# A wait on all earlier PSUM evacuations at the entry of every layer of a two-block transformer kernel

**Profiler page.** The page is one execution under the profiler, slowest core; times in us unless marked ns, Lnnn a source line. Parts: engine busy times, 40 slices in busy tenths (PEclk is TensorE's granted clock), DMA queues, the critical chain, the costliest instruction groups (busy, mean ns, idle before and its releaser), DMA issues.

```text
span 3243.6 us, 47832 instructions
## 1 busy us (share of the span) xinstructions
PE 3054.0 (94%) x20862; PEld 2823.4 (87%) x20862; DVE 1722.7 (53%) x1448; ACT 1267.7 (39%) x1116; POOL 163.9 (5%) x107
## 2 busy tenths in 40 slices
PE   5889899799999999899999999999987999999998
PEld 4888887699889997689998888999977998899887
DVE  6866776685434444544356774333645444444444
ACT  2323334344334443335343333443333443344433
POOL 0011110000000000000113330000000000000000
PEclk8888999899999999999999999999998999999999
DMA  9987667596556655545440004555544555555553
GB/s 351 339 285 248 232 212 270 176 334 224 182 188 187 183 182 179 182 156 171 154 160 8 5 1 143 181 181 194 179 154 135 182 181 183 192 183 181 170 194 117
DMA packets 300423, 596.75 MB, mean 184 GB/s; under 512 B 12128, under 2 KB 17760, under 8 KB 299744
## 3 DMA queue, kind: packets, MB, share of 16 engines
q1 hardware_dynamic: 298976, 590.35, 54.6%
q10 hardware_dynamic: 1280, 3.93, 0.5%
HBM read 584.03 MB, written 6.29 MB: 182 GB/s over the span
## 4 chain that ended last, share of the span: by engine, by line
PE 84%; DVE 7%; DMA 3%; ACT 3%; issue 2%; POOL 1%; SPq 0%; ACTq 0%; DVEq 0%
PE ps L2137 31%; PE ps L2097 24%; PE ps L2602 9%; PE ps L2493 3%; PE ps L2230 3%; PE ps L2245 2%; DVE wL L1264 2%; PE ps L2720 2%; DMA swap_q<-proj 2%; PE ps L2206 2%; DVE ada_acc L1388 1%; ACT wH L742 1%; DMA ada<-w_ada 1%; PE ps L2172 1%; POOL proj L1973 1%
## 5 line engine op out<-in xcount | busy, mean ns | idle before, releaser
L1264 DVE TENSOR_TENSOR wL<-raw,wH 128x2048 fp32r<-128x2048 f32 x436 | 1006.5, 2309 | 1246.1 <-ACT wH L742 1245.4
L742 ACT ACTIVATE wH<-raw 128x2048 fp32r<-128x2048 f32 x436 | 834.2, 1914 | 1342.8 <-PE ps L2137 540.1
L2137 PE MATMUL ps<-actH,wH 128*128 128x256 f32 x2816 | 802.0, 285 | 17.1 <-issue 7.8
L2137 PE MATMUL ps<-actL,wH 128*128 128x256 f32 x2816 | 800.2, 284 | 0.0
L2137 PE MATMUL ps<-actH,wL 128*128 128x256 f32 x2816 | 800.0, 284 | 0.0
L2137 PEld LDWEIGHTS ps<-actH,wH 128*128 128x128 f32 x2816 | 543.7, 193 | 20.7 <-issue 14.8
L2137 PEld LDWEIGHTS ps<-actL,wH 128*128 128x128 f32 x2816 | 543.9, 193 | 0.3 <-issue 0.2
L2137 PEld LDWEIGHTS ps<-actH,wL 128*128 128x128 f32 x2816 | 543.7, 193 | 0.0
L2097 PE MATMUL ps<-wH,hidH 128*128 128x512 f32 x1024 | 407.1, 398 | 1.1 <-DVE wL L1264 1.1
L2097 PE MATMUL ps<-wH,hidL 128*128 128x512 f32 x1024 | 406.1, 397 | 0.0
L2097 PE MATMUL ps<-wL,hidH 128*128 128x512 f32 x1024 | 406.1, 397 | 0.0
(11 more groups left out here) (395 smaller groups left out, 3877.3 us busy)
## 6 DMA issues: line engine op xcount, KB each, us to landing
raw<-w_in SPq DMA_DIRECT2D x96, 1024.0 KB, 5.2
ada<-w_ada SPq DMA_DIRECT2D x80, 1024.0 KB, 8.3
raw<-w_up SPq DMA_DIRECT2D x64, 1024.0 KB, 5.3
raw<-w_down SPq DMA_DIRECT2D x64, 1024.0 KB, 5.1
raw<-w_mlp_up SPq DMA_DIRECT2D x64, 1024.0 KB, 5.4
raw<-w_mlp_down SPq DMA_DIRECT2D x64, 1024.0 KB, 5.0
raw<-w_gates SPq DMA_DIRECT2D x48, 1024.0 KB, 5.1
raw<-w_o SPq DMA_DIRECT2D x16, 1024.0 KB, 6.6
```

The costliest lines, as they stand in the source:

```text
L742: nc.scalar.activation(wH[:, s % SPLIT if L[name]["spg"] > 1 else r % SPLIT, :, :], raw[:, slot, :, :], ACT.Copy).then_inc(wh_ready, 1)
L1264: nc.vector.tensor_tensor(wL[:, b, :, :], raw[:, slot, :, :], wH[:, b, :, :].bitcast(F32), ALU.subtract).then_inc(wl_ready, 1)
L2137: ins = nc.tensor.matmul(out, w[:, b, k, cols], v[:, kk, :], start=(kk == 0 and j == 0 and n % 2 == 0), stop=(kk == STEP_K * spg - 1 and j ...
```

**Old kernel.**

| | before |
|---|---|
| median of 3 runs | 3245.37 us (3244.99 to 3247.21) |
| profiled execution, its own time | 3245.37 us |
| span in the profile | 3243.6 us |
| PE busy | 3054.0 us, 94% of the span |
| PEld (weight load, overlaps PE) | 2823.4 us, 87% |
| DVE busy | 1722.7 us, 53% |
| ACT busy | 1267.7 us, 39% |
| chain that ended last: PE, DVE, DMA, ACT | 84%, 7%, 3%, 3% |
| granted TensorE clock, mean | 0.964 |

**Task.**

```python
# block 1
mod = silu(c) @ w_ada + b_ada                       # 2048 -> 6 * 2048
h = modulate(rms_norm(x), shift_m, scale_m)
o = mixers(h @ w_in) @ w_o                          # sparse and block attention
x = x + gate_m * rms_norm(o)
h = modulate(rms_norm(x), shift_f, scale_f)
f = square(relu(h @ w_up)) @ w_down                 # 2048 -> 8192 -> 2048
x = x + gate_f * rms_norm(f)
# block 2
u = rms_norm(x)
m = sum(sigmoid(gates) * (y_b @ w_branch_b) for three branches)   # two attentions and RWKV-7
x = x + rms_norm(m @ w_out)
hdn = square(relu(rms_norm(x) @ w_mlp_up))
x = x + rms_norm(hdn @ w_mlp_down)
```

**Modification.** At the entry of every layer that goes through the two helpers, TensorE now waits until all groups of all earlier layers have been evacuated. The same wait, which stood in front of `w_out2` alone, is taken out there and comes from the helper instead.

```diff
@@ def layer_t(name, xH, xL, arrives=None, rows=None):
                 spg = L[name]["spg"]
 
+                pe.wait_ge(evacuated, 2 + L[name]["g0"])
+
                 def body(i, r):
 
                     pe.wait_ge(evacuated, grp(name, i, r) + 1)
@@ def layer(name, xH, xL, arrives=None, turn=None, opening=None):
 
                 spg = L[name]["spg"]
+
+                pe.wait_ge(evacuated, 2 + L[name]["g0"])
 
                 def body(i, r):
 
                     pe.wait_ge(evacuated, grp(name, i, r) + 1)
@@
             over_groups(pe, "branch", 1, branch)
-            pe.wait_ge(evacuated, 2 + L["w_out2"]["g0"])
             layer_t("w_out2", actH, actL, None, (2, diag_a))
```

**Effect.** Run time went up by 0.97%.

The changed kernel takes 3277.32 us (median of 5 runs, 3275.85 to 3282.36) against 3245.37 us before (5 runs, 3244.99 to 3248.34): a ratio of 1.0097, 95% interval 1.0085 to 1.0109. It is slower, as forecast, but by 32 us where 18.4 us were forecast, and it lies above the range that ended at 3268 us. The profiled execution has a span of 3272.6 us, 29.0 us more than the one before.

A forecast was written before the change was run, and what follows sets the result against it. The prediction took TensorE to set the pace where the change acts. Six entries at about 3.07 us cost 18.4 us, nothing is removed, and added to 3245.4 us this gives 3264 us, range 3260 to 3268 us.

The forecast's parts named there:

- What bounds, and where the wait bites: TensorE sets the pace; the new wait costs time at six entries: down_0, up_1, down_1, down2_0, up2_1, down2_1.
- The length of a pause: At each of six entries TensorE waits for ScalarE's split and evacuation: about 3.07 us each, 18.4 us in all.
- 0.14 us from the release to the first matmul: At a paying entry, a released matmul was taken to follow its releaser by 0.14 us (1221.11 to 1221.25).
- That nothing comes back: Little returns: splits follow TensorE's steps, and PE is busy 184.11 of 187.00 us in the stretch of down_1.
- So I expect no change of clock: The granted clock is 1.00 over down_1's stretch despite its one long pause, so the new pauses leave it unchanged.
- the work on coefficient rows in down_1: Taken as TensorE's one long pause in that stretch, started by TensorE itself and moving along, with the clock at 1.00.

**Why the prediction was half right: the pauses were as forecast, the clock was not.**

- **What bounds, and where the wait bites: right.** TensorE sets the pace in the feed-forward layers, and the new wait holds it back at the entries of exactly six layers, the feed-forward layers that take over from another one (down_0, up_1 and down_1 of the first network, down2_0, up2_1 and down2_1 of the second). In the trace after, TensorE's waits on the two ScalarE instructions that copy a layer's last accumulators out of PSUM are new: 11.9 us at four entries and 5.9 us at two.
- **The length of a pause: right.** The forecast was 3.07 us an entry, 18.4 us in all; the distance between two entries grew by 2.96 us for the pause, 17.8 us in all. The forecast took 0.14 us from the release to the first matmul, read off a release by VectorE; here, behind ScalarE, it was 0.05 us. With the pauses filled by matmuls that nothing uses, so that the clock did not fall, the kernel took 1.0056 times the time before (1.0043 to 1.0069), which is 18.2 us. That it meets the forecast so closely is in part luck: the rows of that kernel give 19.5 us, pauses of 2.96 us and first steps 0.3 us longer than before.
- **That nothing comes back: right.** Outside the pauses, the first steps behind them and one other stretch, the whole span gave back 0.9 us.
- **"So I expect no change of clock": wrong, and this is the step that failed.** The change took 32 us (29.0 us between the two traces, 10.6 us more than forecast), and the main cause of what was missing is that TensorE's clock falls behind the pause. In the layer down_0, after 2.97 us without work, the matmuls soon start 0.43 us apart instead of 0.23, at a granted clock of 0.50, the lower of its two levels (1.2 and 2.4 GHz). The first step (the matmuls of one weight block) takes 7.5 us instead of 5.6 to 5.8. At five of the six entries the first step is 1.6 to 1.8 us longer, 9.1 us with the sixth, down_1, whose clock stayed at 1.00 and whose first step grew by 0.26 us. Some 0.3 us an entry, 1.7 us in all, stay with the pauses filled and the clock at 1.00, a small term that the forecast left out; the other 7.3 us are the clock. They are not the splits or transfers that the pause moved: with the pauses filled, ScalarE and VectorE did the same work in the first step as in the changed kernel (2.10 and 1.36 us in down_0), the transfers ran on in the pause (322 GB/s against 331), the clock stayed at 1.00, the first step took 5.9 us, and the kernel was 8.5 us faster than the change on the same chip (3267.91 against 3276.44 us), 7.3 us of it at the entries by the traces.
- **Where the mistake came from.** The forecast took the work on coefficient rows in down_1 for a long pause of TensorE that left the clock at 1.00. The chain of waits has a gap of 6 us there between two pieces of matmuls, but the chain shows what held the end up, not what TensorE did meanwhile. It was working on the step before, and was idle for 0.57 us. The timeline of the kernel before:

```profile
1220.28 0.39 PE L2097 MATMUL ps<-wH,hidL 128*128 128x512 f32 x1
1221.25 0.48 PE L2097 MATMUL ps<-wH,hidH 128*128 128x512 f32 x1 [0.57 <-DVE wL L1264]
```

The rest of the 2.89 us in which TensorE was not busy in the stretch from 1183 to 1370 us, 2.3 us, lies behind the last matmul of the layer, at 1367.7 us.

- **The rows that would have told.** The entry of up2_0 in the kernel before has a pause of 3.65 us. In its chain of waits, a step of 48 matmuls, 5.76 us elsewhere, takes 8.22 us there:

```profile
2482.09 3.65 issue
2485.73 8.22 PE ps L2137 x48
```

The windows of the kernel before give the clock in a pause of 9.55 us that came shortly before, then in the pause of 3.65 us and in that step:

```profile
2468.31:2477.86 9.55, 0.00 (x1) 0.01 (x1) 7.52 (x7) 8.52 (x11) 0.00 (x0) 0.60 0.35 110
2482.20:2485.60 3.40, 0.00 (x0) 0.00 (x0) 3.40 (x8) 2.11 (x2) 0.00 (x0) 0.50 0.00 0
2485.73:2493.95 8.22, 8.22 (x50) 8.22 (x51) 2.10 (x1) 0.00 (x0) 0.00 (x0) 0.69 0.41 131
```

The clock fell in the long pause and stayed at 0.50 through a short burst of transposes. So this step shows what a fallen clock costs, but not that a pause of 3 us is enough. Two other pauses, both entered at a clock of 1.00, come closer: behind 3.30 us of idle time, at 81.66 us, it was 0.50, and behind 2.25 us, at 629.76 us, it was still 1.00.

```profile
78.00:81.60 3.60, 3.60 (x31) 3.45 (x29) 1.47 (x3) 0.00 (x0) 0.00 (x0) 1.00 1.03 380
81.66:84.96 3.30, 0.00 (x1) 0.00 (x1) 2.79 (x5) 0.00 (x0) 0.00 (x0) 0.91 1.05 387
85.00:88.00 3.00, 3.00 (x15) 3.00 (x15) 2.07 (x4) 0.00 (x0) 0.00 (x0) 0.50 1.05 389
...
629.76:632.01 2.25, 0.00 (x1) 0.00 (x0) 2.25 (x5) 1.06 (x1) 0.00 (x0) 1.00 0.00 0
632.01:635.00 2.99, 2.99 (x25) 2.99 (x26) 2.99 (x6) 1.20 (x2) 0.00 (x0) 1.00 0.00 0
```

A pause of 3 us lies between them: the trace of the kernel before gave a reason to count on a possible fall, not the answer.

The Trainium skill, "TensorE: Matmul & The Clock Gate", in its section on the HAM clock gate, has two levels for TensorE's clock, and says that the lower one is the default and that activity releases it. The trace agrees: in down_0 of the changed kernel the granted clock is 1.00 up to the end of the pause, 0.50 from about 0.6 us into the first step, and 1.00 again once the matmuls have run for some microseconds. For 512 columns at the lower level the same page of the Trainium skill, in the section that begins "Wait", gives 426.7 ns from start to start; the changed kernel shows 0.43 us.

- **What stays open.** In one stretch of the second block's input projection (w_in2), which the change does not touch, the same instructions took 26.74 us in both traces of the change, with a granted clock of 0.81, and 23.8 us at 0.93 in the kernel before. Measured one group of matmuls further it is 40.8 us in both traces of the change and 37.8 to 37.9 us in the four others, the kernel with the filled pauses among them. Why the clock stays low for longer there was not tried; these 3.0 us are a part of the miss whose cause is not shown. Why the entry of down_1 kept its clock in both traces of the change was not tried either.

A cheaper form of the same wait came out of it: with the evacuation ahead of the split of step 1 (ScalarE's rounded copy of the layer's second weight block), the pause is 1.11 us, the clock holds at all six entries, and the kernel takes 1.0020 times the time before (1.0011 to 1.0030).

**What to carry to other kernels.**

Where TensorE sets the pace, price a new wait as its length plus what the clock may do behind it: look in the kernel before for a pause of that length on TensorE's own timeline, one that is entered at a full clock, and compare the step behind it with the same step elsewhere. A gap between two pieces of the chain of waits is not yet a pause of the engine. And where a wait on an evacuation is needed, see what stands ahead of the evacuation on its engine: here 1.9 of the 3.0 us were a split of the next weight block, which could come later.

**What the runs showed of the hardware.**

A pause of 2.97 us on TensorE was followed by a granted clock of 0.50 at most entries: at ten of twelve in the two traces of the change, and at one of two where only up_1 and up2_1 had the wait. A pause of 1.11 us at the same entries was followed by it at none of six. Idle time is not the only thing behind which the clock falls: in the w_in2 stretch TensorE was busy for all of 23.77 us, and the mean clock was 0.93. Matmuls on constants that nothing uses, run through the pauses, kept the clock at 1.00 at all six entries.

Where the clock holds, a first step still costs 0.3 us more behind a pause. About 0.10 us of it is the second matmul, which started 0.33 to 0.35 us after the first instead of 0.23 (512 columns); the rest is overlap that is gone, as without a pause the first matmul of down_0 started 0.16 us before the profile's end of the one ahead of it (819.13 and 819.29 us).
